# Dense feed-forward in two parts with Winograd down products, and six modulation sums moved into the next mixer

## What was changed

- The dense stage first makes all gate and up products, then all down products. The hidden activations of all seven groups are kept, in seven homes in SBUF.
- Each down product becomes seven half products (two 512-column matmuls each), one PSUM bank for each of the seven over all groups. VectorE makes four sums of the weights (`T1` to `T4`, 128x1024) and four of the activations (`S1` to `S4`, 128x256) for every group, and combines the seven banks at the end.
- The order of the gate and up products changes to 1, 2, 7, 5, 4, 6, 3, and two of the weight sums are written over quarters of the weights that have been used.
- Of the twelve modulation parts, six stay in the dense stage, in halves. The other six become items 6 to 11 of the next mixer's slots, with their sums at six places in VectorE's program there.
- The fold of the modulation over partitions and its use come in two halves, the second one in that mixer.

```diff
@@ -240,36 +240,49 @@
             w_in = I["w_in_2"][l]
             L2.append({})
             L = L2[l]
+
+            def modulation_before(j):
+                if l:
+                    ada_item(1, j)
+
+            modulation_before(6)
             L["qkv"] = [columns(w_in, 512 * j, 512) for j in range(2)]
+            modulation_before(7)
             L["nq"] = columns(w_in, 2048, 512)
             L["qkv"].append(columns(w_in, 1024, 512))
             L["kv"] = [columns(w_in, 2560, 512)]
             L["cmp"] = [item(I["w_cmp1_2"][l, kind].rearrange("(l d) e -> d l e", d=NSA_D)) for kind in range(2)]
             part_of[L["cmp"][1]] = NSA_D
             L["kv"].append(columns(w_in, 3072, 296))
+            modulation_before(8)
             L["z"] = columns(w_in, 1536, 512)
-            L["mg"] = [columns(w_in, 3368 + 512 * j, 512) for j in range(3)]
+            L["mg"] = [columns(w_in, 3368, 512)]
+            modulation_before(9)
+            L["mg"] += [columns(w_in, 3368 + 512 * j, 512) for j in range(1, 3)]
             L["oa"] = rows(I["w_oa_2"][l], 0)
+            modulation_before(10)
             L["ob"] = rows(I["w_ob_2"][l], 0)
+            modulation_before(11)
             L["mg"].append(columns(w_in, 3368 + 1536, 512))
             L["out"] = [rows(I["w_out_2"][l], 512 * j) for j in range(2)]
             if l == 0:
                 w1, w3, w2 = I["w1_dense_2"][0], I["w3_dense_2"][0], I["w2_dense_2"][0]
-                FFN_FIRST, FFN_ADA, dense = len(items), {}, []
+                FFN_FIRST, dense = len(items), []
                 ORDER = slot_order()
 
                 def next_slot():
                     return ORDER[(len(items) - FFN_FIRST) % SLOTS]
 
+                for n in range(2 * GROUPS):
+                    if n % 2 == 0:
+                        dense.append([])
+                    dense[-1].append(columns((w1, w3)[n % 2], 512 * (n // 2), 512, next_slot()))
+                    if n in (4, 8, 12):
+                        ada_item(1, n // 4 - 1, next_slot())
                 for g in range(GROUPS):
-                    dense.append([columns(w1, 512 * g, 512, next_slot()), columns(w3, 512 * g, 512, next_slot())])
-                    if g:
-                        FFN_ADA[g] = (2 * g - 2, 2 * g - 1)
-                        for j in FFN_ADA[g]:
-                            ada_item(1, j, next_slot())
-                    if g:
-                        dense[g - 1].append(rows(w2, 512 * (g - 1), next_slot()))
-                dense[-1].append(rows(w2, 512 * (GROUPS - 1), next_slot()))
+                    dense[g].append(rows(w2, 512 * g, next_slot()))
+                    if g % 2:
+                        ada_item(1, 3 + g // 2, next_slot())
                 L["ffn"] = dense
...
@@ -2182,6 +2196,8 @@
                     mm.then_inc(sem("item_used"), 1)
                 elif j == 6:
                     mix_turn(0)
+                    if l:
+                        ada_fold(pe, 1, PSA[:, 0, 512:536], (1,))
...
@@ -2202,6 +2218,8 @@
             wait_item(pe, L["out"][0])
             need(pe, "ymt_taken")
             for hf in range(2):
+                if l and hf:
+                    pe.wait_ge(sem("modulated"), 3)
...
@@ -2403,7 +2421,11 @@
                     dve.tensor_tensor(MT[:, t, 4 * a:4 * a + 4, :], LAT[:, t, 4 * a:4 * a + 4, 0, :],
                                       mask.unsqueeze(1).broadcast_to([P, 4, DN_C]), ALU.mult)
 
+            if l:
+                sum_ada(dve, 1, 6)
             conv(0)
+            if l:
+                sum_ada(dve, 1, 7)
             conv(1)
...
@@ -2469,6 +2491,8 @@
                     need(dve, "inv_z")
                     if n < LAST:
                         masked(a, n + 1)
+                if l and n == LAST:
+                    sum_ada(dve, 1, 8)
...
@@ -2514,6 +2538,8 @@
             e.then_inc(sem("dn_out_taken"), 1)
             dve.memset(PC, 0.0)
 
+            if l:
+                sum_ada(dve, 1, 9, range(0, 5))
...
@@ -2548,6 +2574,8 @@
             dve.tensor_reduce(o_ss, sq.rearrange("p t (h e) -> p (t h) e", e=64), AX.X, ALU.add)
             dve.drain()
             k = dve_rs_ask(dve, o_ss, 1.0 / DN_D, EPS)
+            if l:
+                sum_ada(dve, 1, 9, range(5, KC + 1))
             dve_pair_scores(dve, l, 0)
...
@@ -2576,8 +2604,13 @@
                     gated((k - 4) // 2, (k - 4) % 2)
             dve.wait_ge(sem("att_values"), att_base(l + 1))
             dve.tensor_copy(OBT[:, 2:4, :].rearrange("p c t -> p (c t)"), PSB[:, 3, :]).then_inc(sem("ob_ready"), 1)
+            if l:
+                sum_ada(dve, 1, 10)
+                sum_ada(dve, 1, 11)
             dve.wait_ge(sem("item_used"), released(L["ob"]))
             for hf in range(2):
+                if l and hf:
+                    dve_modulation(dve, 1, PSA[:, 0, 512:536], (1,))
...
+        USUAL = (1, 2, 7, 5, 4, 6, 3)
+        FIRST_ITEMS = [(0, 1), (0, 2), (1, 1), (0, 5), (0, 7), (0, 6), (0, 4), (0, 3)] + [(1, p) for p in USUAL[1:]]
+        PRODUCTS = FIRST_ITEMS + [(n, p) for n in range(2, FFN_ITEMS) for p in USUAL]
         product_at = {what: k + 1 for k, what in enumerate(PRODUCTS)}
-        last_of_slot = {n: max(product_at[n, p] for p in (1, 2, 4, 7)) for n in range(FFN_ITEMS)}
+        last_of_slot = {n: product_at[n, 3] for n in range(FFN_ITEMS)}
...
+        DOWN = [(0, 1), (0, 2)]
+        for g in range(GROUPS - 2):
+            DOWN += [(g + 1, 1), (g + 1, 2)] + [(g, p) for p in (7, 5, 4, 6, 3)]
+        DOWN += [(GROUPS - 1, 1), (GROUPS - 1, 2)] + [(g, p) for g in (GROUPS - 2, GROUPS - 1) for p in (5, 6, 3)]
+        DOWN += [(g, p) for g in (GROUPS - 2, GROUPS - 1) for p in (7, 4)]
+        down_at = {what: len(PRODUCTS) + k + 1 for k, what in enumerate(DOWN)}
+        last_down = {g: max(down_at[g, p] for p in (1, 2, 3, 7)) for g in range(GROUPS)}
+        DOWN_BANK = {1: PSA[:, 0, 0:512], 2: PSA[:, 0, 512:1024], 5: PSA[:, 1, 0:512], 3: PSB[:, 0, :], 6: PSB[:, 1, :],
+                     4: PSB[:, 2, :], 7: PSB[:, 3, :]}
+        DOWN_SUMS = [(0, "T1"), (0, "T3"), (0, "S1"), (0, "S3"), (0, "S2"), (0, "T2"), (0, "S4"), (0, "T4")]
+        DOWN_SUMS += [(g, k) for g in range(1, GROUPS) for k in ("T1", "T3", "S1", "S3", "S2", "T2", "S4", "T4")]
+        down_sum_at = {what: len(SUMS) + k + 1 for k, what in enumerate(DOWN_SUMS)}
...
-            def down(g, tiles=range(NT)):
-                W, hid = view(fs[g][2]), HIDDEN[g % 2]
-                for q in range(4):
-                    for t in tiles:
-                        for hf in range(2):
-                            mm = pe.matmul(PSA[:, t, 512 * hf:512 * hf + 512], hid[:, t, q, :], W[:, q, 512 * hf:512 * hf + 512],
-                                           start=(g == 0 and q == 0), stop=(g == GROUPS - 1 and q == 3))
-                return mm
+            def down(g, p):
+                at = down_at[g, p]
+                left = {1: hidden_part(g, 0, 0), 2: hidden_part(g, 0, 1), 4: hidden_part(g, 1, 1), 7: s_home(g, "S3"),
+                        5: s_home(g, "S1"), 6: s_home(g, "S2"), 3: s_home(g, "S4")}[p]
+                right = {1: down_part(g, 0, 0), 2: down_part(g, 1, 0), 3: down_part(g, 1, 1), 7: t_home(g, "T3"),
+                         5: t_home(g, "T1"), 6: t_home(g, "T2"), 4: t_home(g, "T4")}[p]
+                if p == 1:
+                    wait_item(pe, fs[g][2])
+                    pe.wait_ge(sem("hidden"), g + 1)
+                else:
+                    for k in {7: ("S3",), 5: ("S1",), 4: ("T4",), 6: ("T2",), 3: ("S4",)}.get(p, ()):
+                        pe.wait_ge(sem("ffn_sums"), down_sum_at[g, k])
+                if (g, p) in ((0, 7), (0, 4)):
+                    pe.wait_ge(sem("ffn_added"), 4 * FFN_ITEMS)
+                before = at == len(PRODUCTS) + 1 or at - 1 in last_down.values()
+                for q in range(2):
+                    mm = pe.matmul(DOWN_BANK[p], left[:, q, :], right[:, q, :], start=(g == 0 and q == 0), stop=(g == GROUPS - 1 and q == 1))
+                    if before and q == 0:
+                        mm.then_inc(sem("item_used"), 1)
+                mm.then_inc(sem("ffn_product"), 1)
...
-            for g in range(1, GROUPS):
-                for n in (2 * g, 2 * g + 1):
-                    for p in USUAL:
-                        product(n, p)
-                wait_item(pe, fs[g - 1][2])
-                pe.wait_ge(sem("hidden"), g)
-                down(g - 1).then_inc(sem("item_used"), 1)
-            wait_item(pe, fs[-1][2])
-            pe.wait_ge(sem("hidden"), GROUPS)
-            ada_fold(pe, 1, PSB[:, 0, S:S + 48])
-            down(GROUPS - 1, (0,)).then_inc(sem("out_half"), 1)
-            down(GROUPS - 1, (1,)).then_inc(sem("item_used"), 1)
+            for n in range(2, FFN_ITEMS):
+                for p in USUAL:
+                    product(n, p)
+            for g, p in DOWN:
+                if (g, p) == (GROUPS - 1, 3):
```

(196 more changed lines are left out.)

## The program it belongs to

```python
for l in range(DEPTH):
    mod = c_act @ w_ada[l] + b_ada[l]
    sh_m, sc_m, g_m, sh_f, sc_f, g_f = [m[:, None, :] for m in jnp.split(mod, 6, -1)]
    h = rms_norm(x, norm_mix[l]) * (1.0 + sc_m) + sh_m
    proj = h @ w_in[l]
    ...
    o_a = gated_delta_rule(d_q, d_k, d_v, beta, g_log)
    o_a = rms_norm(o_a, dn_norm[l]) * jax.nn.silu(dn_z.reshape(b_, s_, DN_HEADS, DN_DV))
    y_a = o_a.reshape(b_, s_, DN_HEADS * DN_DV) @ w_oa[l]
    ...
    y_b = o_b @ w_ob[l]
    gate_a, gate_b = jnp.split(jax.nn.sigmoid(m_g), 2, -1)
    y = (gate_a * y_a + gate_b * y_b) @ w_out[l]
    x = x + g_m * y
    h = rms_norm(x, norm_ffn[l]) * (1.0 + sc_f) + sh_f
    if l % 2 == 0:
        f = (jax.nn.silu(h @ w1) * (h @ w3)) @ w2
    else:
        f = moe_ffn(h, w_router[l // 2], w1_moe[l // 2], w3_moe[l // 2], w2_moe[l // 2])
    x = x + g_f * f
```

## The kernel as it stood

| what | value |
| --- | --- |
| time, median of 3 runs (lowest, highest) | 2269.43 us (2262.68, 2270.03) |
| profiled execution: its time, its span | 2266.03 us, 2264.2 us |
| granted TensorE clock | 0.997 of full speed |
| busy: PE, DVE, ACT | 2216.1 us (98%), 830.1 us (37%), 456.0 us (20%) |
| chain that ended last: PE, DVE, DMA | 88%, 4%, 2% |
| dense stage, from its first product to the entry of the next mixer | 828.95 us to 1102.72 us |
| next mixer | up to about 1405 us |
| expert stage: what the DMA engines moved | 400 to 409 GB/s in most slices |

### Its profile

One profiled execution on the slowest core, in us unless ns is written; L12 is line 12 of the kernel. 1 busy time (PEld: TensorE's weight loads), 2 busy tenths in 40 slices (PEclk: granted clock), 3 DMA queues, 4 the chain that ended last, 5 costly groups with the idle time before them and its releaser, 6 DMA issues.

```text
span 2264.2 us, 36191 instructions
## 1 busy us (share of the span) xinstructions
PE 2216.1 (98%) x15474; PEld 1278.6 (56%) x15474; DVE 830.1 (37%) x1805; ACT 456.0 (20%) x907; POOL 59.0 (3%) x74
## 2 busy tenths in 40 slices
PE   8999999999999999999999999999999999999997
PEld 6745866757775468878767545433443334443332
DVE  3473667344555447777455543100000001000000
ACT  2322434523423320000242341100000000000000
POOL 3400000000000010000000000000000000000000
PEclk9999999999999999999999999999999999999999
DMA  9954746333322276776314236999999999999998
GB/s 326 202 211 178 256 178 239 113 121 121 108 95 91 93 267 218 266 272 228 145 42 150 92 132 263 379 409 400 409 408 409 400 409 409 401 396 389 409 405 326
DMA packets 216370, 586.74 MB, mean 259 GB/s; under 512 B 17713, under 2 KB 24577, under 8 KB 216209
## 3 DMA queue, kind: packets, MB, share of 16 engines
q1 hardware_dynamic: 212176, 577.07, 68.1%
q0 software_dynamic: 3488, 6.01, 1.4%
q10 hardware_dynamic: 544, 1.34, 0.2%
HBM read 583.33 MB, written 1.06 MB: 258 GB/s over the span
## 4 chain that ended last, share of the span: by engine, by line
PE 88%; DVE 4%; DMA 2%; ACT 2%; SPq 1%; DVEq 1%; issue 1%; ACTq 0%
PE PSB L3170 17%; PE PSA L421 10%; PE PSA L405 9%; PE PSB L2944 8%; PE PSA L3222 7%; PE PSB L3186 5%; PE PSA L2954 4%; PE PSA L2055 3%; PE PSA L2197 2%; PE PSA L3241 2%; PE PSA L831 2%; PE PSA L844 2%; PE PSA L441 2%; DMA RING<-in_w_moe 2%; PE PSB L1696 2%; PE PSB L2180 1%
## 5 line engine op out<-in xcount | busy, mean ns | idle before, releaser
L3170 PE MATMUL PSB<-RING,Y 128*64 128x512 f32 x1776 | 405.2, 601 | 12.5 <-DMA RING<-in_w_moe 8.5
L405 PE MATMUL PSA<-RING,HT 128*128 128x512 f32 (+1 forms) x704 | 305.7, 583 | 1.1 <-ACT small L1886 0.8
L3170 PEld LDWEIGHTS PSB<-RING,Y 128*64 128x64 f32 x1776 | 123.3, 137 | 238.6 <-issue 224.3
L421 PE MATMUL PSA<-HT,RING 128*128 128x256 f32 x1024 | 229.4, 382 | 1.8 <-issue 1.2
L421 PEld LDWEIGHTS PSA<-HT,RING 128*128 128x128 f32 x1024 | 193.7, 191 | 31.4 <-issue 5.0
L3429 DVE TENSOR_TENSOR PROJ<-PROJ,PSB 128x512 f32<-128x512 f32 x28 | 18.2, 685 | 518.8 <-PE PSB L3170 518.8
L405 PEld LDWEIGHTS PSA<-RING,HT 128*128 128x128 f32 x704 | 130.0, 191 | 136.7 <-issue 131.8
L3222 PE MATMUL PSA<-RING,ROW 128*64 128x512 f32 (+1 forms) x976 | 192.4, 546 | 11.5 <-DMA RING<-in_w_moe 8.7
L3222 PEld LDWEIGHTS PSA<-RING,ROW 128*64 128x64 f32 x976 | 68.3, 137 | 126.4 <-issue 107.2
L391 DVE SCALAR_TENSOR_TENSOR RING<-RING,small 128x512 f32<-128x512 f32 x168 | 126.3, 752 | 12.8
L3186 PEld LDWEIGHTS PSB<-RING,Y 128*32 128x32 f32 (+1 forms) x2240 | 78.2, 115 | 73.1 <-issue 61.3
(11 more groups left out here) (568 smaller groups left out, 2617.0 us busy)
## 6 DMA issues: line engine op xcount, KB each, us to landing
RING<-in_w_moe SPq DMA_DIRECT2D x326, 1024.0 KB, 14.1
RING<-in_w_ada SPq DMA_DIRECT2D x24, 2048.0 KB, 9.8
RING<-in_w_dense SPq DMA_DIRECT2D x21, 2048.0 KB, 12.5
RING<-in_w_in SPq DMA_DIRECT2D x20, 2048.0 KB, 8.1
RING<-in_w_in_c SPq DMA_DIRECT2D x15, 2048.0 KB, 7.8
RING<-in_w_in_ab SPq DMA_DIRECT2D x9, 2048.0 KB, 12.8
RING<-in_w_out SPq DMA_DIRECT2D x4, 2048.0 KB, 7.9
RING<-in_w_out_ab SPq DMA_DIRECT2D x3, 2048.0 KB, 8.9
```

The source lines that it names most:

```text
L405: mm = pe.matmul(PSA[:, lane[k], 512 * t:512 * t + cols], HT[:, c, P * t:P * t + P], W[:, c, 0:cols], start=(c == 0), stop=(c == KC - 1))
L421: mm = pe.matmul(PSA[:, lane[k], S * j:S * j + S], W[:, c, P * j:P * j + P], HT[:, c, :], start=(c == 0), stop=(c == KC - 1))
L3170: mm = pe.matmul(WIDE_BANKS[i][WIDE * which:WIDE * which + WIDE, :], HTG[:, c, WIDE * which:WIDE * which + WIDE], weights(which, c - per * ...
```

## Expected

TensorE was taken to bound the dense stage; -12.0 + 4.2 + 7.2 = -0.6 us, plus one or two microseconds for the experts' loads, gave no change: 2270 us, range 2261 to 2279, chance 0.58 for within 0.3%.

## Timing with the edit

About level: a run takes 0.24% more time than it did.

| kernel | median (lowest, highest) | ratio to the kernel before, 95% interval |
| --- | --- | --- |
| before | 2267.23 us (2262.68, 2272.35) | |
| with the change | 2271.45 us (2269.39, 2278.70) | 1.0024 (1.0017 to 1.0032) |

By the ratio the kernel with the change is 0.24% slower, and the interval leaves out 1; the two medians lie 4.2 us apart, which is 0.19%. In the profiled executions the span grows from 2264.2 to 2268.7 us.

The account below looks back on a forecast made before the run.

Parts of the forecast that it names:

- The down products: Dense stage: fourteen matmuls per group instead of sixteen, 0.859 us each, take 12.0 us from TensorE's chain; VectorE's additions fit beside.
- The sum in the inverse: Last inverse level in the next mixer: a moved modulation sum of about 7.6 us delays VectorE's subtraction, costing about 4.2 us.
- The slot: Mixer's load ring: the last gate projection takes the first attention output weights' slot, about 7.2 us of waiting.
- The other sums: Next mixer: four moved modulation sums fall into VectorE's waits, and two run beside the second output product.
- The step that failed: Mixer: the waits at the last inverse level and last gate projection were counted as about 4.2 and 7.2 us.
- The experts' loads: Expert stage: its loads start behind a later output weight, costing one or two microseconds more.
- The sum and the number: Whole kernel: terms sum to -0.6 us, plus one or two microseconds for the experts' loads; forecast 2270 us.
- The strongest way to slower: Expert stage: up to 4 MB of delay, 10 us, reaches the end undiminished, about 2279 us; chance of slower 0.23.

## Afterwards

### Why the prediction was right about no change within 0.3%, and where it was short

**The down products.** The prediction said that fourteen matmuls instead of sixteen for each of the seven groups take 14 matmuls of 0.859 us, 12.0 us, from the chain. Right: the dense stage went from 273.77 to 261.67 us, 12.1 us less, and TensorE waited for none of the sums that VectorE makes for the down products.

**The sum in the inverse.** It said that the modulation sum of about 7.6 us, placed behind VectorE's two waits for the last inverse level, would hold TensorE for about 4.2 us; the two times that it gave for this, 1248.4 and 1244.46 us, are only 3.9 us apart. The wait was right: the sum took 7.8 us and TensorE waited 4.12 us.

**The slot.** It said that the last gate projection would now share a slot with the first attention output weights and load only once these had been used, for about 7.2 us of waiting. Right: the wait was 7.12 us.

**The other sums.** It said that the other moved sums lie in idle time of VectorE or run beside the second output product. Right: no other wait of TensorE in that mixer grew.

**The step that failed is what the two waits cost beyond their length.** The prediction counted each wait by its length and brought the end to 0.6 us less, plus one or two microseconds for the later loads of the experts. In the trace TensorE was granted only half its clock, 1.2 GHz, for a stretch behind both waits: the 64 small products behind the first took 3.59 us instead of 2.05, and the first four matmul records behind the second took 3.41 us instead of 1.88. That is 1.5 us each. It came again in the two kernels that keep one of the waits: 1.6 us in slow products behind the first with only the second wait removed, 2.1 us behind the second with only the first removed. Between the pieces of the chain before and behind them, the two places cost 5.3 and 8.8 us, 14.1 us in all against 12.1 us gained. The Trainium skill, "TensorE: Matmul & The Clock Gate", section "Why this matters for your kernels", names idle gaps between bursts of matmuls as what brings the lower clock back. The trace agrees at these two places: the granted clock was 0.53 of full speed from 1238 to 1241 us and 0.62 from 1347 to 1351 us, and 1.00 in the stretch behind each.

**The experts' loads, the second term that was off.** It gave them one or two microseconds. TensorE's waits for experts' weights grew by 0.9 us only, from 17.2 to 18.1 us, and the expert stage was as long as before. What did come in there, 2.1 us between `out` and the first expert product, is for the most part another stretch at half the clock: granted 0.50 from 1418.0 to 1421.6 us, where the kernel before had 1.00 at that point, and twelve records of the products that gather the experts' tokens took 3.57 us there instead of 1.90.

**The sum and the number.** The prediction's sum was 0.6 us less, and with one or two microseconds for the experts' loads 0.4 to 1.4 us more; the profiles show 4.3 us more. Beyond the sum came 2.7 us at the two waits, 0.4 us in the fold and small steps and 2.1 us on the way into the expert stage, less some tenths elsewhere. "Within 0.3%" held by little: the ratio is 1.0024 and its interval reaches 1.0032. That the forecast of 2270 us lies 1.5 us from the measured 2271.45 us is in part luck, as it was counted from 2269.43 us, and the kernel before took 2267.23 us beside the change.

**The strongest way to slower** that the prediction saw was that the delay of the experts' weights, 10 us, would reach the end undiminished, at 2279 us. It did not: with both waits removed and the same loads kept, the kernel took 2257.09 us, and the waits for experts' weights stood at 18.3 us.

**The main cause of the measured outcome, shown:** the 12.1 us gained in the dense stage are real and reach the end but for some 3 us; the change is 0.24% slower because of where two of the six moved modulation parts were put. With only the ring order swapped, so that the last gate projection no longer waits for the slot of the attention output weights, the kernel took 2261.76 us (ratio to before 0.9981, 0.9972 to 0.9991), and in its profile the stretch with that load was 8.8 us shorter than with the change. With only the modulation sum in the inverse placed ahead of VectorE's two waits for the last inverse level it took 2267.46 us (1.0007, 0.9998 to 1.0016); its profile was 6.1 us shorter than the change's from 1193 us to the projection behind the delta rule's first products, and lost 2.9 us to a stretch at half the clock ahead of that. With both it took 2257.09 us (0.9960, 0.9946 to 0.9974), 0.64% less than the change as it was made.

**What stays open.** Of the 12.1 us, about 9 us remain at the end with both places changed. In that profile 2.1 us are lost up to the projection behind the delta rule's first products, with a stretch at half the clock on the way, and 2.1 us on the way into the expert stage, where the clock is again at 0.65 from 1405 to 1410 us. Neither stretch is in every profile of the changed kernels: the first is missing with the change as it was made, and the second with only one of the two places changed, where the twelve gather records took 1.90 us. The one profile of the kernel before has neither. Whether the change makes them more frequent, and why the clock falls there, stays open.

### What to carry to other kernels

A load that is moved into a ring of slots moves every load behind it by one place: count, for each item behind it, which item it now waits for, and when that one is used up. Work that is to fill an engine's idle time must stand ahead of the wait that makes the idle time, not behind it: 7.8 us of work on VectorE, meant for an idle time of 7.45 us, cost 5.3 us when it stood behind the wait, and TensorE's wait for it was gone when it stood ahead. A wait of TensorE is to be priced at more than its length where the clock falls behind it: here waits of 4.1 and 7.1 us each cost 1.5 us more in slow matmuls.

### What the runs showed of the hardware

The clock also fell at a place with far shorter idle times, and not always. TensorE at this place of the mixer, first with the change as it was made, then with the ring order swapped and the sum placed ahead (start us, us, engine, line, tiles, count, idle before and its releaser):

```profile
1183.23 1.37 PE L1892 MATMUL PSA<-MODB,RING 64*64 64x33 f32 x40 [0.72 <-issue]
1185.02 1.24 PE L419 MATMUL PSA<-RING,HT 128*128 128x296 f32 x4 [0.41 <-ACT small L1900]
```

```profile
1182.17 1.47 PE L1892 MATMUL PSA<-MODB,RING 64*64 64x33 f32 x40 [0.73 <-issue]
1184.05 2.31 PE L419 MATMUL PSA<-RING,HT 128*128 128x296 f32 x4 [0.40 <-ACT small L1900]
```

The same instructions with the same idle times of 0.7 and 0.4 us before them go on at full clock in one execution and at half in the other (2.31 us instead of 1.24 us). The stretches, with the change and then with both edits (columns: us; busy of PE, PEld, DVE, ACT, POOL; granted clock; DMA share; GB/s):

```profile
1185.00:1188.00 3.00, 2.98 (x66) 2.48 (x68) 0.62 (x2) 0.62 (x2) 0.00 (x0) 1.00 0.75 224
```

```profile
1184.00:1187.00 3.00, 2.96 (x18) 1.89 (x20) 0.00 (x0) 0.00 (x0) 0.00 (x0) 0.50 0.75 229
1187.00:1190.00 3.00, 3.00 (x62) 3.00 (x61) 0.76 (x2) 0.66 (x2) 0.00 (x0) 0.50 1.05 403
```

The profile with only the sum placed ahead and that with only the ring order swapped show the same slow place (0.50 from 1184 to 1187 us in both). The two edits act on the program only behind this place, at about 1222 us and 1313 us. The Trainium skill, "TensorE: Matmul & The Clock Gate", section "What's actually happening", says of the start of a kernel that the same kernel shows different numbers of slow matmuls from run to run. These executions show such a difference in the middle of a kernel, 2.31 us against 1.24 us, though they are of kernels that differ by the two later edits. The mean granted clock of a whole execution is lower with the waits than without: 0.990 to 0.995 with the change, 0.992 to 0.995 with only the sum placed ahead, 0.994 to 0.997 with only the ring order swapped, 0.996 to 0.998 with both, and 0.994 to 0.999 before. It varies without the two waits as well: in the runs of the kernel before that were taken beside the edits, the execution at 0.994 took 2270.93 us, and the three at 0.999 took 2263.47 to 2265.47 us.
